# A transformer step: Strassen-form MLP with three PSUM banks for each pair of hidden tiles, weight sums formed in place, and weight low parts shared by VectorE and GpSimd

## The edit

Both the signs of the activation sums and the order of the products' operands are set so that products that are added into the same quadrant can be accumulated by TensorE in one PSUM bank: a pair now uses three banks (odd and even pairs have different ones) in the order 0, 1, 0, 2, 0, 1, 0, and only products 0, 1 and 3 start a bank afresh. Between two products in a bank its content so far is read: ScalarE copies it after products 0, 1 and 2, VectorE reads it after products 3, 4 and 5, and ScalarE reads it through a relu after product 6. VectorE's own additions go from seven a pair to three. The right lower quarter of `h_hi` and `h_lo` is negated in place once by ScalarE.

Raw weights are loaded as half-unit blocks (256 KB) into 15 places, in "items" of seven or eight blocks, with one item being used while the next is loaded. VectorE forms the four weight sums of a pair in place over four of the loaded blocks; for the rounds it does so 12 parts ahead of TensorE, at three places of the sequence for each pair. The low parts of the blocks with even number in an item (12 of 22 a round) are now made by VectorE, 8 parts ahead, in one operation of 512 columns; GpSimd keeps the others (10 of 22), in two operations of 256 columns each. TensorE waits for both engines' counts. The number and the shapes of the matmuls are as before.

```diff
+        raw_a = sb("raw_a", [P, 4, PART], to=ff)
+        raw_b = sb("raw_b", [P, 4, PART], to=ff)
...
-        s_sum = sb("s_sum", [P, 4, PART], to=up)
+        raw_c = sb("raw_c", [P, 4, PART], to=up)
...
+        SUMS = (1, 2, 4, 5)
+        FREED_BY = ((0,), (1, 2), (2, 5), (3,), (4,), (5,), (6,), (6,))
...
+        def block_at(it, x):
+            if it % 2 == 0:
+                return (raw_a if x < 4 else raw_c)[:, x % 4, :]
+            return raw_b[:, x, :] if x < 4 else w_raw[:, (x - 4) // 2, PART * (x % 2):PART * (x % 2 + 1)]
+        def block_source(it, x):
             first, second = slice(0, PART), slice(PART, 2 * PART)
-            if i < LAST_PART and x < 2 * PRODUCTS:
-                p, q = divmod(x, PRODUCTS)
-                v = 2 * FG * t + 2 * p
-                if 1 <= q <= 4:
-                    return s_sum[:, q - 1, :], (s_summed, 4 * (2 * t + p) + q)
-                w, half = {0: (v, first), 5: (v, second), 6: (v + 1, second)}[q]
-                return raw_at(w)[:, half], raw_sem(w)
-            j, h = divmod(x - 2 * PRODUCTS if i < LAST_PART else x, 2)
-            v = 2 * FG * t + (FG if i < LAST_PART else 0) + j
-            return raw_at(v)[:, (first, second)[h]], raw_sem(v)
-        def up_bank(x):
-            return (s_bank[0][:, 0:EVEN], s_bank[1][:, 0:EVEN], t_bank[:, 0:EVEN], o_bank[:, 0:EVEN],
-                    acc[:, 2, 0:EVEN], acc[:, 3, 0:EVEN])[x % UP_BANKS]
-        def up_evicted(n, q):
-            return (up_kept, 2 * n + q + 1) if q < 2 else (up_added, 7 * n + (1, 3, 4, 6, 7)[q - 2])
+            if is_up(it):
+                u = FF0 + 3 * FG + 2 * FG * (it // 3) + 2 * (it % 3)
+                j, half = ((0, first), (1, first), (0, first), (0, second), (0, first), (0, second), (1, second))[x]
+            else:
+                u = FF0 + 3 * FG + 2 * FG * (it // 3) + (FG if it < ITEMS_FF - 1 else 0)
+                j, half = x // 2, (first, second)[x % 2]
+            return weights[u + j][:, half]
...
+        def block_sem(it, x):
+            if is_up(it) and x in SUMS:
+                return sums_added, 4 * sum(1 for k in range(it) if is_up(k)) + (4, 1, 2, 5).index(x) + 1
+            return block_plain(it, x)
+        def by_dve(i):
+            return item_of(i)[1] % 2 == 0
+        def lo_count(i):
+            return (part_lo_dve if by_dve(i) else part_lo), sum(by_dve(k) == by_dve(i) for k in range(i + 1))
+        def up_bank(n, x):
+            banks = ((s_bank[0][:, 0:EVEN], s_bank[1][:, 0:EVEN], t_bank[:, 0:EVEN]),
+                     (o_bank[:, 0:EVEN], acc[:, 2, 0:EVEN], acc[:, 3, 0:EVEN]))[n % 2]
+            return banks[(0, 1, 0, 2, 0, 1, 0)[x]]
...
+                for it in range(2, ITEMS_FF):
+                    for x in (0, 1, 3, 4, 6, 2, 5, 7):
+                        if x == 7 and is_up(it):
+                            continue
+                        for y in (FREED_BY[x] if is_up(it - 2) else (x,)):
+                            sp.wait_ge(*lo_count(first_part(it - 2) + y))
+                        load_block(it, x)
...
+                    if not by_dve(i):
+                        hi, lo = part_at(i)
+                        src = block_at(it, x)
+                        pool.wait_ge(part_hi, i + 1)
+                        for a in range(0, PART, 2 * P):
+                            cols = slice(a, a + 2 * P)
+                            op = pool.tensor_tensor(lo[:, cols], src[:, cols], hi[:, cols].bitcast(F32), ALU.subtract)
+                        op.then_inc(part_lo, 1)
...
+                    for part in (h_hi, h_lo):
+                        act.activation(part[:, KT // 2:KT, RIGHT], part[:, KT // 2:KT, RIGHT].bitcast(F32), ACT.Copy,
+                                       scale=-1.0).then_inc(norm1_hi, 1)
...
-                            act.wait_ge(up_added, 7 * (n - 1))
-                        for q in range(PRODUCTS):
-                            act.wait_ge(half_done, HALF0 + STEPS * t + PRODUCTS * p + q + 1)
-                            if q < 2:
-                                act.activation(kept[:, p, q, :], up_bank(PRODUCTS * p + q), ACT.Copy).then_inc(up_kept, 1)
-                            if p == 1 and q == 0:
+                            act.wait_ge(up_added, 3 * (n - 1))
+                        for x in range(PRODUCTS):
+                            act.wait_ge(half_done, HALF0 + STEPS * t + PRODUCTS * p + x + 1)
+                            if x < 3:
+                                act.activation(kept[:, p, x, :], up_bank(n, x), ACT.Copy).then_inc(up_kept, 1)
+                            if x == 6:
+                                act.wait_ge(hid_lo_done, FG * STRASSEN + 2 * n)
+                                act.activation(hid[:, 1, LEFT], up_bank(n, x), ACT.Relu, scale=-1.0).then_inc(up_kept, 1)
+                            if p == 1 and x == 0:
                                 hidden_high(n - 1)
-                            part_high(PARTS * t + PRODUCTS * p + q + len(W_AT))
+                            part_high(PARTS * t + PRODUCTS * p + x + len(W_AT))
...
-                            t_add(t_sum1, res[:, KT // 2:KT, RIGHT], t_sum0[:, :, :])
+                            t_add(t_sum1, t_sum0[:, :, :], res[:, KT // 2:KT, RIGHT])
...
-                            t_add(t_sum0, res[:, KT // 2:KT, LEFT], t_sum1[:, :, :])
+                            dve.scalar_tensor_tensor(t_sum0[:, :, :], t_sum1[:, :, :], -1.0, res[:, KT // 2:KT, LEFT],
+                                                     ALU.mult, ALU.subtract).then_inc(t_summed, 1)
...
-                            dve.wait_ge(norm1_lo, 2 * KT + 3)
-                            s_sums(0)
-                        if m == 2:
-                            s_more(0)
                         if m == 3:
                             t_rest(3, t_sum0, h_hi[:, 0:KT // 2, RIGHT], h_lo[:, 0:KT // 2, RIGHT])
+                        if m == 4:
+                            for x in (4, 1, 2, 5):
+                                add_block(0, x)
+                            part_rest(0)
+                        if m == 5:
+                            part_rest(2)
                         if m == 6:
-                            s_sums(1)
-                            s_more(1)
+                            part_rest(4)
+                            add_block(1, 4)
+                            add_block(1, 1)
+                        if m == 7:
+                            part_rest(6)
+                            add_block(1, 2)
+                            add_block(1, 5)
+                            part_rest(7)
...
+            def part_rest(i):
+                if i >= ALL_PARTS or not by_dve(i):
+                    return
+                hi, lo = part_at(i)
+                dve.wait_ge(part_hi, i + 1)
+                dve.tensor_tensor(lo, block_at(*item_of(i)), hi.bitcast(F32), ALU.subtract).then_inc(part_lo_dve, 1)
+            def add_block(it, x):
+                y = {4: 1, 1: 6, 2: 1, 5: 2}[x]
+                dve.wait_ge(*block_plain(it, x))
+                dve.wait_ge(*(block_sem(it, y) if x in (2, 5) else block_plain(it, y)))
+                done = block_sem(it, x)[1]
+                if x == 1:
+                    dve.wait_ge(sums_added, done - 1)
+                dve.tensor_tensor(block_at(it, x), block_at(it, x), block_at(it, y), ALU.add).then_inc(sums_added, 1)
+            def sums_at(j):
+                if j + 12 >= ALL_PARTS:
+                    return
+                it, x = item_of(j + 12)
+                if it < 2 or not is_up(it):
+                    return
+                if x == 0:
+                    add_block(it, 4)
+                    add_block(it, 1)
+                if x in (1, 3):
+                    add_block(it, (2, 5)[x // 2])
...
+                        k1, k5, k2 = (kept[:, p, r, :] for r in range(3))
+                        for x in range(PRODUCTS):
+                            if x in (1, 2) and p:
+                                hidden_rest(n - 1, x - 1)
+                            if x == 3:
+                                dve.wait_ge(half_done, step + 4)
+                                dve.wait_ge(up_kept, 4 * n + 3)
+                                dve.wait_ge(hid_lo_done, FG * STRASSEN + 2 * n)
+                                dve.tensor_tensor(hid[:, 0, LEFT], up_bank(n, x), k1, ALU.add).then_inc(up_added, 1)
+                            if x == 4:
+                                dve.wait_ge(half_done, step + 5)
+                                dve.tensor_tensor(hid[:, 1, RIGHT], k5, up_bank(n, x), ALU.subtract).then_inc(up_added, 1)
+                            if x == 5:
+                                dve.wait_ge(half_done, step + 6)
+                                dve.tensor_tensor(hid[:, 0, RIGHT], k2, up_bank(n, x), ALU.subtract).then_inc(up_added, 1)
+                                dve.wait_ge(up_added, 3 * n + 3)
+                                square(n, 0)
+                            if x == 6:
```

(142 more changed lines are left out.)

68 lines of the change are left out of this document (12 added, 56 removed).

## What the kernel has to compute

```python
h = layer_norm(DEEPNORM_ALPHA * h + mixed @ w_out, ln1_g, ln1_b)
f = jnp.square(jax.nn.relu(h @ w_ff1)) @ w_ff2
h = layer_norm(DEEPNORM_ALPHA * h + f, ln2_g, ln2_b)
```

## Baseline

| | before |
|---|---|
| device time, median of 2 | 676.85 us (676.52 to 677.18) |
| profiled execution: span | 675.0 us |
| TensorE matmul busy | 665.1 us, 99% |
| VectorE busy | 428.8 us, 64% |
| ScalarE busy | 321.7 us, 48% |
| GpSimd busy | 409.4 us, 61% |
| chain that ended last, TensorE's share | 90% |
| DMA, mean | 109 GB/s |

### Profiler output for the unedited kernel

The page is one execution under the profiler, slowest core; times in us unless marked ns, Lnnn a source line. Parts: engine busy times, 40 slices in busy tenths (PEclk is TensorE's granted clock), DMA queues, the critical chain, the costliest instruction groups (busy, mean ns, idle before and its releaser), DMA issues.

```text
span 675.0 us, 14063 instructions
## 1 busy us (share of the span) xinstructions
PE 665.1 (99%) x5515; PEld 641.0 (95%) x5515; DVE 428.8 (64%) x798; ACT 321.7 (48%) x640; POOL 409.4 (61%) x502
## 2 busy tenths in 40 slices
PE   8999999999999999999999999999999999999996
PEld 5999999999998689999999999999999999999995
DVE  7746656576663745769986674754937747546246
ACT  6767665777665523546444423325234243252122
POOL 4555233343364325314879987958959779688417
PEclk9999999999999999999999999999999999999998
DMA  6353231232439833311421412412214125125003
GB/s 237 116 181 108 90 95 50 77 103 79 141 104 322 290 101 123 94 33 45 175 94 63 134 62 75 170 65 96 93 63 156 38 73 174 63 95 157 1 1 133
DMA packets 34007, 73.66 MB, mean 109 GB/s; under 512 B 3989, under 2 KB 19381, under 8 KB 33943
## 3 DMA queue, kind: packets, MB, share of 16 engines
q1 hardware_dynamic: 26822, 68.88, 30.9%
q10 hardware_dynamic: 6864, 3.90, 2.0%
q0 software_dynamic: 256, 0.00, 0.0%
HBM read 67.16 MB, written 5.60 MB: 108 GB/s over the span
## 4 chain that ended last, share of the span: by engine, by line
PE 90%; DVE 3%; DMA 2%; ACT 2%; POOL 1%; issue 1%; SPq 0%; ACTq 0%; DVEq 0%
PE acc L1958 26%; PE acc L2357 21%; PE acc L2327 7%; PE s_bank L2386 3%; PE s_bank L2385 3%; PE s_bank L2384 3%; PE o_bank L2068 2%; PE acc L2386 2%; PE acc L2385 2%; PE acc L2384 2%; PE acc L2345 1%; PE acc L2344 1%; PE acc L2346 1%; DMA w_raw<-weights 1%; PE t_bank L2054 1%
## 5 line engine op out<-in xcount | busy, mean ns | idle before, releaser
L755 POOL TENSOR_TENSOR w_lo<-w_raw,w_hi 128x256 fp32r<-128x256 f32 x144 | 123.4, 889 | 153.9 <-ACT w_hi L862 153.9
L835 POOL TENSOR_TENSOR w_lo<-w_raw,w_hi 128x256 fp32r<-128x256 f32 x142 | 119.1, 874 | 33.0 <-ACT w_hi L1238 33.0
L1958 PE MATMUL acc<-h_hi,w_hi 128*128 128x288 f32 (+1 forms) x416 | 128.8, 310 | 0.9 <-DVE h_lo L1332 0.4
L1958 PE MATMUL acc<-h_lo,w_hi 128*128 128x288 f32 (+1 forms) x416 | 119.7, 288 | 0.0
L1958 PE MATMUL acc<-h_hi,w_lo 128*128 128x288 f32 (+1 forms) x416 | 119.6, 288 | 0.0
L1238 ACT ACTIVATE w_hi<-w_raw 128x512 fp32r<-128x512 f32 x71 | 43.9, 629 | 84.7 <-PE acc L2357 54.6
L1958 PEld LDWEIGHTS acc<-h_hi,w_hi 128*128 128x128 f32 x416 | 78.7, 189 | 3.2 <-DVE h_lo L1332 1.6
L2357 PE MATMUL acc<-m_hi,w_hi 128*128 128x256 f32 (+1 forms) x384 | 79.1, 287 | 0.0
L2357 PE MATMUL acc<-m_hi,w_lo 128*128 128x256 f32 (+1 forms) x384 | 79.1, 287 | 0.0
L2357 PE MATMUL acc<-m_lo,w_hi 128*128 128x256 f32 (+1 forms) x384 | 79.0, 287 | 0.0
L1958 PEld LDWEIGHTS acc<-h_lo,w_hi 128*128 128x128 f32 x416 | 78.7, 189 | 0.3
(11 more groups left out here) (398 smaller groups left out, 1858.8 us busy)
## 6 DMA issues: line engine op xcount, KB each, us to landing
w_raw<-weights SPq DMA_DIRECT2D x94, 512.0 KB, 3.5
k_t<-cache_k_a SPq DMA_DIRECT2D x16, 192.0 KB, 3.7
k_t<-cache_k_b SPq DMA_DIRECT2D x16, 192.0 KB, 3.9
v_pg<-cache_v_a SPq DMA_DIRECT2D x8, 192.0 KB, 4.0
v_pg<-cache_v_b SPq DMA_DIRECT2D x8, 192.0 KB, 4.3
k_t<-cache_v_b SPq DMA_DIRECT2D x8, 192.0 KB, 4.5
y_prompt<-y_n SPq DMA_DIRECT2D x6, 256.0 KB, 2.2
xin<-x_prompt SPq DMA_DIRECT2D x4, 256.0 KB, 3.7
```

The costliest lines, as they stand in the source:

```text
L755: op = pool.tensor_tensor(w_lo[:, slot, part], w_raw[:, stage, part], w_hi[:, slot, part].bitcast(F32), ALU.subtract)
L835: op = pool.tensor_tensor(lo[:, cols], src[:, cols], hi[:, cols].bitcast(F32), ALU.subtract)
L1958: mm = pe.matmul(out, w[:, slot, cols(k)], x[:, ks[k], halves(hf)], start=(fresh and k == 0 and pas == 0), stop=last)
```

## Timing with the edit

Run time went up by 1.3%.

| | before | after |
|---|---|---|
| device time, median | 676.85 us | 685.4 us (684.89 to 685.92, 2 runs) |
| ratio to before, 95% interval | | 1.013 (1.010 to 1.0159) |
| profiled execution: span | 675.0 us | 684.1 us |
| TensorE matmul busy | 665.1 us | 668.1 us, 98% |
| VectorE busy | 428.8 us | 440.7 us, 64% |

A forecast was written before the change was run, and what follows sets the result against it. The prediction took TensorE to bound the kernel, so only new waits count: 3.5 us in five rounds and up to 0.6 us in the down group, on 676.9 us, giving 680 us, range 675.5 to 686.

The forecast's parts named there:

- TensorE sets the time, and nothing is to be won off its path: Whole kernel: TensorE, busy throughout both MLP windows, is the bound; fewer PSUM additions and GpSimd's relief gain nothing.
- The wait before product 6, in the five rounds that prepare another: Second pair of a round: TensorE waits about 0.7 us for VectorE's read of product 4, 3.5 us over five rounds.
- VectorE's chain from the start of its read of product 3 to the end of that of product 4: Second pair of a round: two reads, one low part and two weight sums, 3.8 us against 3.0 us of products.
- ScalarE's copies of 0.4 us fit: Shared bank of a pair: ScalarE's copies, 0.4 us each, were claimed to fit, with no wait added.
- VectorE's load in a round: MLP round: VectorE loses 5 us, gains up to 11.5 us, from 28.5 to about 35 us of 45.1; keeps up on average.
- If VectorE's operations are shorter because GpSimd is less busy, these waits vanish: Rounds and down group: with shorter VectorE operations the new waits disappear and the time stays at 676.9 us.
- The low parts on VectorE, the largest load that the forecast adds: Each round: VectorE gains twelve low parts of 512 columns at 0.96 us, up to 11.5 us.
- The total: Whole kernel: 680 us, range 675.5 to 686; chance 0.93 of within 2%, 0.06 of slower by over 2%.
- the 0.6 us of the down group: Plain down group before the rounds: four sums and a low part behind one tile cost up to 0.6 us more.

## Looking back

### Why the prediction was right in direction and low in size, and which of its steps missed

The change made the kernel slower, 685.4 us after 676.85 us. The main cause is a new short deadline: products 0, 2, 4 and 6 of a pair now share one PSUM bank, so TensorE can't start one of them before the last one has been read, and one product (1.5 us) lies between. Twice the reader had older business in front of that read. In five rounds VectorE made a weight low part and two weight sums ahead of its read of product 4, 1.08 us of TensorE a round; at the very first pair ScalarE had weight high parts in front of its copy of the bank that waited for late sums, 2.1 us of waiting and in the profiled execution 1.6 us of lowered clock behind it. With one of the two sums put behind the read the kernel took 680.81 us, with the copy put ahead of the high parts 682.47 us, and with both 677.27 us, 0.1% over the kernel before.

- **TensorE sets the time, and nothing is to be won off its path: right.** The 192 matmuls of a round's down tiles took 24.00 us before and after. GpSimd's busy time fell from 409.4 to 288.4 us for nothing. With both waits repaired the kernel was no faster than before.
- **The wait before product 6, in the five rounds that prepare another: right, with its size too small.** Forecast were 0.7 us a round and 3.5 us in all; a round took 46.16 us instead of 45.08 us, and five rounds lost 5.4 us. VectorE's chain from the start of its read of product 3 to the end of that of product 4 was forecast at 3.8 us, and was 3.7 us (432.80 to 436.48). Part of that is luck: the low part took 0.68 us for the 0.96 us forecast, and the first sum 1.23 us. What the sum left out are the hand-overs at its ends. The chain began 0.20 us after TensorE had started product 4, TensorE started 0.15 us after its end, and the second matmul followed 0.08 us late: together with the chain's 0.65 us over two products, 1.08 us.
- **"ScalarE's copies of 0.4 us fit": wrong, and the largest missing term.** The forecast took the copy's length and not its place in ScalarE's order. It stood behind three high parts, of which two waited for weight sums that VectorE finished at 367.19 and 369.64 us, while product 0, which it copies, had ended at 367.65 us; it began at 370.79 us. The transition cost 4.17 us where up to 0.6 us had been forecast. The forecast had looked at the down group's own tiles, and there it held: once the copy was moved, the trace shows a wait of 0.2 us for them. Moving only ScalarE's copy won back 3.8 us of this stretch in the profile, and 2.9 us of the timed runs (682.47 us).
- **VectorE's load in a round, forecast to go from 28.5 to about 35 us: wrong, 29.5 us.** Weight low parts were priced like weight sums beside a busy GpSimd, 0.96 us, and took 0.81 us on average and 0.68 us where GpSimd paused; the operations that were there before got shorter as well (the hidden low part from 1.14 to 0.77 us). The forecast also added up whole lengths, and in the trace one operation is shown to begin up to 0.1 us before the last one's end: the lengths in that round add up to about 33 us. The error did no harm to the sum, since at the one place that counts GpSimd was at work: the two sums took 1.23 and 1.01 us.
- **"If VectorE's operations are shorter because GpSimd is less busy, these waits vanish": right as a condition but for 0.23 us a round, and it didn't come about.** With GpSimd's operations cut to 16 of 256 columns from the second round on, the same sums took 0.71 and 0.69 us, the wait was gone, and rounds went from 46.16 to 45.31 us, with 45.08 us before the change. In the changed kernel GpSimd still has one low part at work at just that time (two operations, 433.56 to 435.59 us). The Trainium skill ("SBUF — State Buffer", section "SBUF: two separate sides") says that a VectorE operation with two SBUF inputs and a GpSimd operation that reads SBUF need one shared pair of ports, and that "whichever [...] starts first gets the pair for the whole instruction"; this case's traces agree that the two slow each other, with 0.7 us against 1.0 to 1.2 us for the same sum.
- **The low parts on VectorE, the largest load that the forecast adds: no cost of their own once the order is right.** With all of them still there, and one sum and one copy moved, the kernel took 677.27 us. One of them stands in front of the late read with 0.68 us and has its share in that wait. But with all of them back on GpSimd the kernel took 687.45 us, and there single operations of VectorE stood for 4.4 and 7.9 us until GpSimd's run of low parts had ended.
- **The total.** The forecast's terms add up to 676.9 + 3.5 = 680.4 us, or 681.0 us with the 0.6 us of the down group; 3.5 us of stalls were forecast and 8.55 us measured. That 685.4 us still lies inside the range, near its upper end of 686, is owed to the width of the range: no term of the forecast led there. In the profile the rounds lost 5.4 us and the transition 4.17 us.

### What to carry to other kernels

When several results share one accumulator bank, the reader of each has only the time of the work between them, so its place in that engine's program counts and not its length: list what stands in front of it, including whatever waits for a third engine. Ask this separately for the first pass, where the work that later runs ahead is still late. And relief of an engine that isn't the bottleneck bought nothing here, while the banks taken away turned slack into deadlines.

### What the runs showed of the hardware that was not expected

While GpSimd issues elementwise operations without a gap, one VectorE operation with two SBUF inputs can stand for the length of many of them. With all weight low parts on GpSimd, one of 544 columns took 7.91 us beside some ten such operations of about 0.70 us (14 ran without a gap from 396.55 us on, and it began at 399.00), while the same operation takes 0.71 us alone. Four squares of 544 columns took about 4.4 us in the same way. The 7.91 us and the first of the squares ended 0.6 us behind the end of GpSimd's run, so they stood for far longer than the one GpSimd operation that was under way when they began. VectorE's operations with one input in PSUM kept their 0.44 us beside it. In the kernel before, where GpSimd had as many operations, no such case appeared: the same operation took 1.35 us at most, 1.14 us on average in the round shown, beside GpSimd's of 0.74 to 0.93 us on average. Why it came to the one or the other was not tried.

After a TensorE wait of 2.14 us the granted clock was 0.63 over the next 4.6 us in one profiled execution. It was 1.00 behind waits of 2.16 and 2.13 us in two other kernels with the same work up to there, and 0.65 over 4.2 us behind a wait of 3.4 us; five waits of 0.84 us each left it at 1.00.
